# Matrix-memory queries with the weights stationary: 148 moving columns, feature-major

## The chip, the cores and the metric

The kernel runs as one program on the eight NeuronCores of one Trainium2 chip. Each core works by itself on its own tokens, with the same weights, and nothing is exchanged between cores. The metric is the device time in microseconds (us) of the slowest core. Before the change it is 624.7 us, the median of 3 runs (624.22 to 626.46).

## The reference

One layer of a streaming encoder for two groups of tokens, a prompt of 512 and a sample of 64 that continues a stream: a half-step SwiGLU feed-forward, a mixer with two kinds of heads, a second half-step feed-forward, RMS norms around each. What the change touches is the four matrix-memory heads (mLSTM) of the mixer:

```python
mq, mk, mv, mo, mi, mf, aq, akv, ar = jnp.split(h @ w_in, idx, axis=-1)   # h: normed input, 1024 wide
...
s = jnp.einsum('bthd,bshd->bhts', q, k) * d
num = jnp.einsum('bhts,bshd->bhtd', s, v) + w_carry[..., None] * jnp.einsum('bhvk,bthk->bhtv', C, q)
den = jnp.sum(s, axis=-1) + w_carry * jnp.einsum('bhk,bthk->bht', n, q)
den = jnp.maximum(jnp.abs(den), jnp.exp(-m_t))
h = jnp.moveaxis(num / den[..., None], 1, 2)
```

The queries q are `h @ w_mq`, a product of 1024 by 512, four heads of 128 features. A factor per query token multiplies both `num` and the first argument of the maximum, so the quotient stays the same if `exp(-m_t)` is multiplied by that factor too.

## The kernel before

Seven cores share the prompt and one takes the sample. Each core holds 512 token slots (`T`) in four tiles of 128, feature-major: partitions are features, columns are tokens. Of these slots the last 74 (`OWN`) are its own tokens, for which it computes queries, attention, the output projection and the second feed-forward; the other slots only yield keys, values and latents. The queries' products thus concern 74 tokens.

All big products are made from float32 operands that are split into a high part and a low part, both of type float32r: for a weight tile ScalarE copies the high part (`split_hi`, L1191) and VectorE subtracts it from the original (`split_lo`, L1196). A product is then three passes: weights high with tokens high, weights high with tokens low, weights low with tokens high (`passes`). The split input of the mixer is `H_HI` and `H_LO`, 8 feature tiles of 512 tokens each.

The weights of the mixer come as 26 chunks of up to 512 KB in a fixed order: 3 of latents, 4 of keys (`mk`), 4 of attention queries (`aq`), 4 of matrix-memory queries (`mq`), 3 of the second query projection (`uq`), 4 of output gates (`mo`), 4 of values (`mv`). There are five landing buffers (`RAW`) and five buffers for split chunks (`W_HI`, `W_LO`). SyncE issues the load of chunk c when VectorE has split chunk c - 5. ScalarE splits chunk c when PE has used up chunk c - 5. PE waits for the low part of a chunk before it multiplies with it. Every engine's program is written out by hand in one order, and semaphores are all that ties them.

`own_products` (L1318 to L1326) makes the products for own tokens: for each of the 8 feature tiles and each pass, the 74 tokens are the stationary operand and 512 weight columns move. For `mq` that is 24 matmuls into PSUM bank 7, with tokens on the partitions (74 x 512). The scores need the queries with features on the partitions. So VectorE scales bank 7 by the inverse root of each token (`own_inv`) into `MQ` (L2002), PE turns `MQ` with four transposes behind `uq` (L1434), and VectorE copies the result to `MQT` (L2008), which the keys-queries product (L1482) and `CQC` (L2039) read. Between `mq` and these transposes PE turns the attention queries (L1414), the latents (L1420) and the rotated keys (L1425) and makes `uq`; behind them it makes `mo` and then the values, `value_chunk(0)` first (L1455). The values' sums use banks 0 to 3.

The names of the trace: `PS` is PSUM, a name such as `W_HI,H_HI` lists moving and stationary operand, and `128*74 128x512` is rows by columns of the stationary operand, then the moving one. A matmul on plain float32 operands is recorded as two instructions, one on float32r operands as one: L1482 is 16 matmuls in the program and x32 in the trace.

Of the kernel before, what the change touches and what calls it, by code (L numbers as in the profile page):

```python
# [14 lines left out]
P = 128  # L15
D = 1024
KD = D // P
# [4 lines left out]
T = SEQ  # L22
TILES = T // P
HT = T // 2
OWN = -(-SEQ // PROMPT_CORES)
OWN += OWN % 2
OWN0 = T - OWN
# [5 lines left out]
MH = 4  # L33
# [10 lines left out]
MW = MH * P  # L44
MO = MH * OWN
# [8 lines left out]
F32R = mybir.dt.float32r  # L54
ACT = mybir.ActivationFunctionType
ALU = mybir.AluOpType
AX = mybir.AxisListType.X
# [102 lines left out]
def build(nc, a, outs):  # L160
    (o_y, o_kv, o_kr, o_C, o_m) = outs
    ctx = ExitStack()
    with ctx:
# [62 lines left out]
        IDENT, ONES = FILL[:, 0], FILL[:, 1]  # L226
# [12 lines left out]
        INVV = place("INVV", [P, TILES])  # L239
        EPS4 = place("EPS4", [P, 1])  # L240
        COLS = place("COLS", [P, 16])
        Q_SUM, Q_ROOT, Q_FAC, Y_INV, X2_INV, Z_INV = (COLS[0:OWN, i:i + 1] for i in range(6))

        NORMS = place("NORMS", [OWN, 3, 4])
        GC = place("GC", [P, TILES, MH])
        EMC = place("EMC", [P, MH])
        DEN = place("DEN", [P, 4, MH])
# [13 lines left out]
        r_h = Region(h_at + KD * T * 4, u_at)  # L261
        r_raw = Region(rawp_at, uf_at)
        r_u = Region(u_at, wq_at)
        H_HI = r_u("H_HI", [P, KD, T], F32R)
        H_LO = r_u("H_LO", [P, KD, T], F32R)
        vt_at = r_u.at
        VT = r_u("VT", [P, TILES, MH, VP])
        MQT = r_u("MQT", [P, MO])
# [76 lines left out]
        MQ = r_uf("MQ", [OWN, MW])  # L345
# [30 lines left out]
        PS = ctx.enter_context(nc.psum_tensor("PS", [P, 8, 512], F32))  # L376
# [906 lines left out]
        def fpost_pool(pool, p):  # L1283
# [3 lines left out]
            for dst, name in ((KR[ROPE:QKM, :], "key_mask"), (WUK[:], "w_uk"), (WUV[:], "w_uv"), (C0T[:], "state_cols")):  # L1287
# [7 lines left out]
        m = names("m", "gates", "kr", "x1_T", "x1", "ct", "cq", "cq_T", "cq_hi", "cq_lo", "gates_T", "lf", "biased", "ig", "rows", "soft",  # L1295
                  "mm", "em", "k_out", "mq", "c_T", "cf_a", "cf_d", "v_a", "v_d", "mqt", "go", "vk_T", "kt_a", "kt_d", "q_a",
                  "qr", "nb_T", "gc", "arg", "dexp", "tri", "cqc", "s_T", "wgt", "q_T", "qn_a", "qn_d", "qa_T", "qa_a", "qa_d",
                  "kw", "o_T", "os", "hn", "hm", "st_T", "st", "sc", "max", "exp", "prob", "p_T", "pt_a", "pt_d", "oc_T",
                  "oc_a", "oc_d", "at_T", "at", "mt_T", "mt_hi", "mt_lo", "filled")
# [5 lines left out]
        own_inv = INV[0:OWN, TILES:TILES + 1]  # L1305

        def streamed(pe, name, per, n, each):

            k = 0
            for i in range(sum(which[0] == name for which in CHUNK_OF)):  # L1310
                c = CHUNK[name, i]
                chunk_ready(pe, c)
                hi, lo = chunk_tiles(c, per, n)
                for j in range(per):
                    last = each(k, hi[:, j], lo[:, j])
                    k += 1
                last.then_inc(w_used, 1)

        def own_products(bank, cols, a_hi, a_lo, last_k):

            def each(k, hi, lo):
                for i, (w, x) in enumerate(passes(hi, lo, a_hi(k), a_lo(k))):
                    for b in range(hi.shape[-1] // cols):
                        last = nc.tensor.matmul(PS[0:OWN, bank + b, 0:cols], x, w[:, b * cols:(b + 1) * cols],  # L1324
                                                start=k == 0 and i == 0, stop=k == last_k and i == 2)
                return last  # L1326
            return each

        def own_hi(k):
            return H_HI[:, k, OWN0:T]  # L1330

# [13 lines left out]

        def score_bank(g):
            return 4 + g % 4

        def columns_of_heads(h):

# [2 lines left out]
        def mix_pe(pe):  # L1353
# [3 lines left out]
            for i in range(3):  # L1357
                c = CHUNK["lat", i]
                chunk_ready(pe, c)
                hi, lo = chunk_tiles(c, 3, LATW)  # L1360
# [46 lines left out]
            last.then_inc(m["x1_T"], 1)  # L1407

            pe.wait_ge(m["ig"], 1)
            streamed(pe, "mq", 2, MW, own_products(7, MW, own_hi, own_lo, KD - 1))  # L1410

            pe.wait_ge(m["cq"], 1)
            for k in range(KQ):
# [14 lines left out]

            pe.wait_ge(m["cq_lo"], 1)
            streamed(pe, "uq", 1, AH * QK, own_products(0, AH * QK // 2, lambda k: CQ_HI[:, k], lambda k: CQ_LO[:, k], KQ - 1))  # L1430

            pe.wait_ge(m["mq"], 1)
            for h in range(MH):
                last = nc.tensor.transpose(PS[:, 7, h * OWN:(h + 1) * OWN], MQ[:, h * P:(h + 1) * P], IDENT[0:OWN, 0:OWN])  # L1434
            last.then_inc(m["c_T"], 1)


            streamed(pe, "mo", 2, MW, own_products(6, MW, own_hi, own_lo, KD - 1))

# [46 lines left out]
            pe.wait_ge(m["q_a"], 1)  # L1486
            pe.wait_ge(m["cf_a"], 2)
            pe.wait_ge(m["lf"], 1)
            pe.wait_ge(m["ig"], 1)
            value_chunk(0)  # L1490

            pe.wait_ge(m["mqt"], 1)
            pe.wait_ge(m["mm"], 1)
            for h in range(MH):
                nc.tensor.matmul(PS[:, 7, h * OWN:(h + 1) * OWN], SEL[:, h, :], NM[:], start=True, stop=True)
# [422 lines left out]
        def mix_dve(dve):  # L1918
            V = nc.vector

            def step(ins):
                settle(dve, "dve", dve_step, ins)
# [57 lines left out]
                split_lo(dve, c)  # L1980
            dve.wait_ge(roots, QUERY_ROOT)
            dve.wait_ge(m["ig"], 1)
            step(V.reciprocal(Q_FAC, Q_ROOT))
            step(V.tensor_tensor(Q_FAC, Q_FAC, own_inv, ALU.mult))
            V.tensor_scalar(AQ[:], PS[0:OWN, 6, 0:QL], Q_FAC, None, ALU.mult).then_inc(m["cq"], 1)
# [13 lines left out]
            last.then_inc(m["cq_lo"], 1)  # L1999
            split_lo(dve, 18)  # L2000
            dve.wait_ge(w_used, CHUNK["mq", 3] + 1)
            V.tensor_scalar(MQ[:], PS[0:OWN, 7, :], own_inv, None, ALU.mult).then_inc(m["mq"], 1)  # L2002
            dve.wait_ge(m["c_T"], 1)
            V.tensor_copy(CF[:, 1, 0:T], PS[:, 5, :]).then_inc(m["cf_d"], 1)
            for c in range(19, 22):
                split_lo(dve, c)
            dve.wait_ge(m["c_T"], 3)
            V.tensor_copy(MQT[:], PS[:, 7, 0:MO]).then_inc(m["mqt"], 1)  # L2008
            split_lo(dve, 22)

            dve.wait_ge(m["q_a"], 1)
# [80 lines left out]
            den = OS[:, :, P:P + 1].rearrange("p h o -> p (h o)")  # L2092
            step(V.tensor_scalar(DEN[0:OWN, 0], den, -1.0, None, ALU.mult))
            step(V.tensor_tensor(DEN[0:OWN, 0], DEN[0:OWN, 0], den, ALU.max))
            step(V.tensor_tensor(DEN[0:OWN, 0], DEN[0:OWN, 0], EMC[0:OWN], ALU.max))
            step(V.reciprocal(DEN[0:OWN, 1], DEN[0:OWN, 0]))
            V.tensor_tensor(merged, OS[:, :, 0:P], by_head(DEN[0:OWN, 1]), ALU.mult).then_inc(m["hn"], 1)
            normed(2)
# [331 lines left out]
```

## Time and profile before

| | us |
|---|---|
| median of 3 runs | 624.7 |
| profiled execution, device time | 625.67 |
| span of its slowest core (core 3) | 623.6 |
| spans of the eight cores | 618.1 to 623.6 |
| PE busy, share of the span | 605.2, 97% |
| VectorE, ScalarE, GpSimd busy | 82%, 61%, 3% |

The page of the profile gives the busy time of each engine, the chain of work that ended last, and the costliest groups of instructions. A matmul's record is longer than its slot, since matmuls are pipelined: a wide float32r matmul of 512 columns has a record of about 390 ns, and the next one starts some 230 ns after it. So what a matmul costs is read from the starts, or from the chain's time over its count, not from the record. The granted clock of TensorE is 0.989 to 0.996 of full speed as a mean over the span of a core.

### The profile page before, as it was taken

Reading aid. Unit: us, or ns where it says so; the run is one execution under the profiler, and the core shown is the slowest. Engines: PE = TensorE matmul, PEld = TensorE weight load, DVE = VectorE, ACT = ScalarE, POOL = GpSimd, SP = SyncE. Lnnn points to the kernel's source line nnn. Section 1 sums busy time; section 2 is a strip of 40 time slices with the busy share of each in tenths; the row PEclk is TensorE's granted clock in tenths of the full one; section 3 lists DMA queues with packets and bytes.
Section 4 is the critical chain, followed back from the end, with each engine's and each line's share of the span. In section 5 each row is a group of like instructions: output and inputs, shape, how many; then the busy total and the mean of one; then the engine's idle time right before and its main releaser. Section 6 shows DMA issues by size and latency. Waiting matters only on the chain.

```text
span 623.6 us, 10945 instructions; the slowest of 8 cores (618.1 to 623.6 us)
## 1 busy us (share of the span) xinstructions
PE 605.2 (97%) x4150; PEld 531.1 (85%) x4150; DVE 514.3 (82%) x729; ACT 380.7 (61%) x679; POOL 19.4 (3%) x40
## 2 busy tenths in 40 slices
PE   5999999999999999999999999999999899999996
PEld 4899999999999999999989999886786576666663
DVE  2699999889999999899999989678515748999995
ACT  3467666666756555566655656487433747887874
POOL 4000000000000000000000001200002000000000
PEclk9899999999999999999999999999999899999999
DMA  7342422443342324343427430649406097999990
GB/s 215 91 119 69 136 74 79 123 131 99 106 118 86 119 86 136 85 120 84 119 69 222 170 111 30 208 146 264 173 1 219 3 299 239 300 337 344 348 326 21
DMA packets 68666, 94.00 MB, mean 151 GB/s; under 512 B 2680, under 2 KB 59059, under 8 KB 63752
## 3 DMA queue, kind: packets, MB, share of 16 engines
q1 hardware_dynamic: 67168, 90.37, 46.4%
q0 software_dynamic: 1264, 2.88, 1.7%
q8 instruction: 33, 0.54, 0.3%
q14 instruction: 17, 0.14, 0.1%
q10 hardware_dynamic: 184, 0.06, 0.0%
HBM read 92.65 MB, written 0.65 MB: 150 GB/s over the span
## 4 chain that ended last, share of the span: by engine, by line
PE 87%; DVE 5%; DMA 3%; ACT 3%; issue 1%; SPq 0%; DVEq 0%; ACTq 0%
PE PS L553 48%; PE PS L1672 10%; PE PS L1634 6%; PE PS L1455 4%; PE PS L1386 4%; PE PS L599 3%; DMA X<-in_x_cols 2%; PE PS L1339 2%; PE PS L421 2%; PE PS L1605 1%; DMA RAW<-in_w_mo 1%; PE PS L1534 1%; PE PS L1567 1%; PE PS L1324 1%; ACT W_HI L1191 1%
## 5 line engine op out<-in xcount | busy, mean ns | idle before, releaser
L553 PE MATMUL PS<-HHI,WQ_HI 128*128 128x256 f32 x560 | 158.5, 283 | 0.0
L553 PE MATMUL PS<-HLO,WQ_HI 128*128 128x256 f32 x560 | 158.5, 283 | 0.0
L553 PE MATMUL PS<-HHI,WQ_LO 128*128 128x256 f32 x560 | 158.5, 283 | 0.0
L655 ACT ACTIVATE WQ_HI<-SB 128x512 fp32r<-128x512 f32 (+1 forms) x128 | 78.4, 613 | 53.3 <-DVE SB L704 31.2
L553 PEld LDWEIGHTS PS<-HHI,WQ_HI 128*128 128x128 f32 x560 | 107.5, 192 | 0.0
L553 PEld LDWEIGHTS PS<-HLO,WQ_HI 128*128 128x128 f32 x560 | 107.5, 192 | 0.0
L553 PEld LDWEIGHTS PS<-HHI,WQ_LO 128*128 128x128 f32 x560 | 107.5, 192 | 0.0
L1196 DVE TENSOR_TENSOR W_LO<-RING,W_HI 128x1024 fp32r<-128x1024 f32 x74 | 87.9, 1218 | 9.9 <-ACT W_HI L1191 9.0
L553 PE MATMUL PS<-UHI,WQ_HI 128*128 128x256 f32 x308 | 87.8, 285 | 1.1 <-DVE ULO L777 0.5
L553 PE MATMUL PS<-ULO,WQ_HI 128*128 128x256 f32 x308 | 87.1, 283 | 0.0
L553 PE MATMUL PS<-UHI,WQ_LO 128*128 128x256 f32 x308 | 87.1, 283 | 0.0
L1191 ACT ACTIVATE W_HI<-RING 128x1024 fp32r<-128x1024 f32 x74 | 75.7, 1054 | 5.9 <-PE PS L1634 5.8
L553 PEld LDWEIGHTS PS<-UHI,WQ_HI 128*128 128x128 f32 x308 | 59.0, 192 | 2.7 <-issue 2.4
L655 ACT ACTIVATE WQ_HI<-RAWP 128x512 fp32r<-128x512 f32 (+1 forms) x96 | 58.1, 606 | 4.6 <-PE PS L553 3.2
L553 PEld LDWEIGHTS PS<-ULO,WQ_HI 128*128 128x128 f32 x308 | 59.1, 192 | 0.0
L553 PEld LDWEIGHTS PS<-UHI,WQ_LO 128*128 128x128 f32 x308 | 59.1, 192 | 0.0
L637 ACT ACTIVATE SNS<-PS 128x256 f32<-128x256 f32 x64 | 24.7, 385 | 47.3 <-PE PS L553 47.2
L690 DVE TENSOR_TENSOR WQ_LO<-SB,WQ_HI 128x1024 fp32r<-128x1024 f32 (+1 forms) x32 | 38.1, 1190 | 11.6 <-ACT WQ_HI L655 11.5
L709 DVE TENSOR_TENSOR SB<-SB,RAWP 128x512 f32<-128x512 f32 (+1 forms) x64 | 42.9, 670 | 0.6
L674 DVE TENSOR_TENSOR WQ_LO<-RAWP,WQ_HI 128x1024 fp32r<-128x1024 f32 (+1 forms) x32 | 38.0, 1186 | 0.8 <-ACT WQ_HI L655 0.7
L704 DVE TENSOR_TENSOR SB<-RAWP 128x1024 f32<-128x1024 f32 (+1 forms) x32 | 37.9, 1185 | 0.0
L683 DVE TENSOR_TENSOR WQ_LO<-SB,WQ_HI 128x1024 fp32r<-128x1024 f32 (+1 forms) x32 | 37.9, 1185 | 0.0
(367 smaller groups left out, 1172.8 us busy)
## 6 DMA issues: line engine op xcount, KB each, us to landing
RING<-in_w_gu SPq DMA_DIRECT2D x22, 1024.0 KB, 9.6
RAWP<-in_w_ff_gate SPq DMA_DIRECT2D x22, 512.0 KB, 5.6
RAWP<-in_w_ff_up SPq DMA_DIRECT2D x22, 512.0 KB, 6.8
RING<-in_w_dn SPq DMA_DIRECT2D x11, 1024.0 KB, 12.9
RAWP<-in_w_ff_down SPq DMA_DIRECT2D x8, 1024.0 KB, 6.6
RING<-in_w_out SPq DMA_DIRECT2D x4, 1024.0 KB, 7.4
RAWP<-in_w_ff_down SPq DMA_DIRECT2D x4, 768.0 KB, 5.5
X<-in_x_cols SPq DMA_DIRECT2D x4, 512.0 KB, 7.9
```

The lines of the kernel that those rows point to most:

```text
L553: last = nc.tensor.matmul(PS[:, bank, 0:HT], w, h, start=i in (P1, P7, P2) and k == 0 and s == 0, stop=k == n - 1 and s == 2, skip_group_c ...
L655: nc.scalar.activation(wide(WQ_HI[:, i], n), src, ACT.Copy).then_inc(f["w_hi"], 1)
L674: nc.vector.tensor_tensor(wides(WQ_LO[:, P2:P4 + 1:2], n), quarter[:, at_[A12]:4:at_[A22] - at_[A12]], wides(WQ_HI[:, P2:P4 + 1:2], n).bit ...
L683: nc.vector.tensor_tensor(wides(WQ_LO[:, P7:P6 + 1], n), wides(SB[:, 0:3:2], n), wides(WQ_HI[:, P7:P6 + 1], n).bitcast(F32), ALU.subtract) ...
L690: nc.vector.tensor_tensor(wides(WQ_LO[:, P5:P3 + 1:2], n), wides(SB[:, 1:4:2], n), wides(WQ_HI[:, P5:P3 + 1:2], n).bitcast(F32), ALU.subtr ...
L704: nc.vector.tensor_tensor(wides(SB[:, 0:2], n), quarter[:, 0:4:3], quarter[:, at_[A21]:at_[A21] + 1].to_broadcast([P, 2, n, P]), ALU.add). ...
L709: nc.vector.tensor_tensor(wide(SB[:, s + 1], n), wide(SB[:, s], n), quarter[:, at_[(A11, A12)[s - 1]]], ALU.add).then_inc(f["s_done"], 1)
L1191: nc.scalar.activation(W_HI[c % NSPLIT][:, 0:n], raw_slot(c), ACT.Copy).then_inc(w_hi, 1)
L1196: nc.vector.tensor_tensor(W_LO[c % NSPLIT][:, 0:n], raw_slot(c), W_HI[c % NSPLIT][:, 0:n].bitcast(F32), ALU.subtract).then_inc(w_lo, 1)
L1386: last = nc.tensor.matmul(PS[:, 4 + h % 2, :], w, x, start=k == 0 and i == 0, stop=k == KD - 1 and i == 2)
L1634: last = nc.tensor.matmul(PS[0:OWN, 6 + b, :], x, w[:, cols], start=k == 0 and i == 0, stop=k == last_k and i == 2)
L1672: last = nc.tensor.matmul(PS[0:OWN, g % 2, :], x, w, start=k == 0 and s == 0, stop=k == KD - 1 and s == 2)
```

## The change

The `mq` products swap their operands. `turned_products` takes the weights as the stationary operand, 128 features of one head at a time, and the own tokens as the moving one. `H_HI` and `H_LO` become two halves of one tile `H_BOTH`, at the same addresses, so that one matmul can move the high and the low parts of the 74 tokens, 148 columns, over the high part of the weights; a second matmul moves the 74 high columns over the low part of the weights and adds to the first 74 columns. Per feature tile and head there are thus two matmuls, 64 in all. Two heads share a bank: heads 0 and 1 lie in bank 3, heads 2 and 3 in bank 7.

The result is already feature-major, so the four transposes and the copy behind them go. VectorE adds the two groups of 74 columns in one `tensor_reduce` for each bank, straight into `MQT`. The scaling by `own_inv` is left out of the queries; instead `exp(-m_t)` is multiplied by `OWN_ROOT`, the reciprocal of `own_inv`, where the denominator's maximum is taken. As bank 3 is now read by the reduces and `value_chunk(0)` writes it, PE waits for `mqt` ahead of that chunk; before, this wait stood behind the chunk.

```diff
+        def turned_products(k, hi, lo):
+
+            for h in range(MH):
+                dst = PS[:, QUERY_BANKS[h // 2], h % 2 * 2 * OWN:(h % 2 + 1) * 2 * OWN]
+                cols = slice(h * P, (h + 1) * P)
+                nc.tensor.matmul(dst, hi[:, cols], H_BOTH[:, :, k, OWN0:T], start=k == 0 and h % 2 == 0, stop=False,
+                                 skip_group_check=True)
+                last = nc.tensor.matmul(dst[:, 0:OWN], lo[:, cols], H_HI[:, k, OWN0:T], start=False, stop=k == KD - 1,
+                                        skip_group_check=True)
+            return last
...
             pe.wait_ge(m["ig"], 1)
-            streamed(pe, "mq", 2, MW, own_products(7, MW, own_hi, own_lo, KD - 1))
+            streamed(pe, "mq", 2, MW, turned_products)
...
-            pe.wait_ge(m["mq"], 1)
-            for h in range(MH):
-                last = nc.tensor.transpose(PS[:, 7, h * OWN:(h + 1) * OWN], MQ[:, h * P:(h + 1) * P], IDENT[0:OWN, 0:OWN])
-            last.then_inc(m["c_T"], 1)
...
-            pe.wait_ge(m["ig"], 1)
+            pe.wait_ge(m["mqt"], 1)
             value_chunk(0)
-            pe.wait_ge(m["mqt"], 1)
...
+            V.reciprocal(OWN_ROOT, own_inv)
             step(V.reciprocal(Q_FAC, Q_ROOT))
...
-            V.tensor_scalar(MQ[:], PS[0:OWN, 7, :], own_inv, None, ALU.mult).then_inc(m["mq"], 1)
+            for b, bank in enumerate(QUERY_BANKS):
+                parts = PS[:, bank, 0:4 * OWN].rearrange("p (h s n) -> p h n s", h=2, s=2)
+                last = V.tensor_reduce(MQT[:, 2 * b * OWN:2 * (b + 1) * OWN].rearrange("p (h n) -> p h n", n=OWN), parts, AX,
+                                       ALU.add)
+            last.then_inc(m["mqt"], 1)
...
-            dve.wait_ge(m["c_T"], 3)
-            V.tensor_copy(MQT[:], PS[:, 7, 0:MO]).then_inc(m["mqt"], 1)
...
-            step(V.tensor_tensor(DEN[0:OWN, 0], DEN[0:OWN, 0], EMC[0:OWN], ALU.max))
+            step(V.scalar_tensor_tensor(out=DEN[0:OWN, 0], in0=EMC[0:OWN], scalar=OWN_ROOT, in1=DEN[0:OWN, 0], op0=ALU.mult,
+                                        op1=ALU.max))
```

On PE, the end of the `mq` products and what follows. In these listings the output's shape stands last, and the numbers behind names only tell buffers apart. Before:

```order
L1324 MATMUL PS<-W_HI_111,H_HI 74x512
L1324 MATMUL PS<-W_HI_111,H_LO 74x512
L1324 MATMUL PS<-W_LO_112,H_HI 74x512
L1414 MATMUL PS<-FILL,AQ 128x74 x3
L1420 MATMUL PS<-FILL,CT 128x128 x8
L1425 MATMUL PS<-FILL,KROT 32x128 x4
```

The same place after the change:

```order
L1334 MATMUL PS<-H_BOTH,W_HI_110 128x148
L1336 MATMUL PS<-H_BOTH,W_LO_111 128x74
L1427 MATMUL PS<-FILL,AQ 128x74 x3
L1433 MATMUL PS<-FILL,CT 128x128 x8
L1438 MATMUL PS<-FILL,KROT 32x128 x4
```

The three wide matmuls of a feature tile have become four pairs of narrow ones, of which the last pair is shown; what follows has kept its order.

On PE, the end of `uq` and the start of `mo`. Before:

```order
L1324 MATMUL PS<-W_HI_107,CQ_HI 74x384 x2
L1324 MATMUL PS<-W_HI_107,CQ_LO 74x384 x2
L1324 MATMUL PS<-W_LO_108,CQ_HI 74x384 x2
L1434 MATMUL PS<-FILL,MQ 128x74 x4
L1324 MATMUL PS<-W_HI_109,H_HI 74x512
```

The same place after the change:

```order
L1324 MATMUL PS<-W_HI_106,CQ_HI 74x384 x2
L1324 MATMUL PS<-W_HI_106,CQ_LO 74x384 x2
L1324 MATMUL PS<-W_LO_107,CQ_HI 74x384 x2
L1324 MATMUL PS<-W_HI_108,H_BOTH 74x512 x2
L1324 MATMUL PS<-W_LO_109,H_BOTH 74x512
```

The four transposes of `MQ` are gone. The high and low parts of the tokens now bear one name, so two rows of `mo` read as one with x2.

On VectorE, from the attention queries' low part to the first values chunk. Before:

```order
L1997 SCALAR_TENSOR_TENSOR CQ_LO<-PS,GCOLS,CQ_HI 128x74 x3
L1196 TENSOR_TENSOR W_LO_110<-RAW_116,W_HI_109 128x1024
L2002 TENSOR_SCALAR MQ<-PS,INV 74x512
L2004 COPY CF<-PS 128x512
L1196 TENSOR_TENSOR W_LO_112<-RAW_117,W_HI_111 128x1024
L1196 TENSOR_TENSOR W_LO_104<-RAW_113,W_HI_103 128x1024
L1196 TENSOR_TENSOR W_LO_106<-RAW_114,W_HI_105 128x1024
L2008 COPY MQT<-PS 128x296
L1196 TENSOR_TENSOR W_LO_108<-RAW_115,W_HI_107 128x1024
```

The same place after the change:

```order
L2004 SCALAR_TENSOR_TENSOR CQ_LO<-PS,GCOLS,CQ_HI 128x74 x3
L1196 TENSOR_TENSOR W_LO_109<-RAW_115,W_HI_108 128x1024
L2011 TENSOR_REDUCE MQT<-PS 128x148 x2
L2015 COPY CF<-PS 128x512
L1196 TENSOR_TENSOR W_LO_111<-RAW_116,W_HI_110 128x1024
L1196 TENSOR_TENSOR W_LO_103<-RAW_112,W_HI_102 128x1024
L1196 TENSOR_TENSOR W_LO_105<-RAW_113,W_HI_104 128x1024
L1196 TENSOR_TENSOR W_LO_107<-RAW_114,W_HI_106 128x1024
```

Two reduces stand where `MQ` was scaled, and the copy to `MQT` is gone from between the splits of the last `mo` chunk and the first `mv` chunk.

## Rows read from the trace of the kernel before

**Rows 1.** The page: busy time, and the chain that ended last by engine.
```profile
PE 605.2 (97%) x4150; PEld 531.1 (85%) x4150; DVE 514.3 (82%) x729; ACT 380.7 (61%) x679; POOL 19.4 (3%) x40
...
PE 87%; DVE 5%; DMA 3%; ACT 3%; issue 1%; SPq 0%; DVEq 0%; ACTq 0%
```

**Rows 2.** Spans and granted TensorE clock of the cores.
```profile
core 2: 623.2 us, clock 0.989
core 3: 623.6 us, clock 0.990
```

**Rows 3.** Timeline of PE, core 3, 412 to 470: start, length, matmuls, idle before.
```profile
420.94 0.47 PE L1324 MATMUL PS<-W_HI,H_HI 128*74 128x512 f32 x1
...
426.58 0.36 PE L1414 MATMUL PS<-FILL,AQ 74*128 74x74 f32 x3
...
428.51 0.57 PE L1324 MATMUL PS<-W_HI,CQ_HI 128*74 128x384 f32 x2 [0.27 <-DVE CQ_LO L1997]
...
431.70 0.42 PE L1434 MATMUL PS<-FILL,MQ 74*128 74x74 f32 x4
431.92 0.43 PE L1324 MATMUL PS<-W_HI,H_HI 128*74 128x512 f32 x1
...
437.95 0.47 PE L1455 MATMUL PS<-W_HI,H_HI 128*128 128x512 f32 x1 [0.28 <-DVE W_LO L1196]
```

**Rows 4.** Timeline of PE, core 2, 415 to 452: the query transposes and the next small block.
```profile
430.31 0.42 PE L1434 MATMUL PS<-FILL,MQ 74*128 74x74 f32 x4
...
441.62 1.11 PE L1495 MATMUL PS<-NM,SEL 4*128 4x74 f32 x8
```

**Rows 5.** Chain that ended last, 380 to 520: start, us, what.
```profile
405.17 10.91 PE PS L1386 x48
...
425.87 7.78 DMA RAW<-in_w_mo
...
436.58 1.24 DVE W_LO L1196
...
457.06 2.01 PE PS L1472 x16
...
461.82 3.53 PE PS L1482 x32
...
479.13 0.89 PE PS L1558 x8
...
492.50 5.16 PE PS L1567 x32
```

**Rows 6.** Same chain, 102 to 210: first half-step FFN.
```profile
101.90 108.20 PE PS L553 x901
```

**Rows 7.** Weight loads by shape, 380 to 520: count, busy, mean ns.
```profile
L1455 PEld LDWEIGHTS PS<-W_HI,H_LO 128*128 128x128 f32 x32 | 6.0, 188 | 1.1
...
L1324 PEld LDWEIGHTS PS<-W_HI,H_LO 128*74 128x74 f32 x24 | 3.4, 143 | 1.4
```

**Rows 8.** Timeline of DVE, core 3, 404 to 462.
```profile
429.84 0.74 DVE L2002 TENSOR_SCALAR MQ<-PS,INV 74x512 f32<-74x512 f32 x1
...
435.91 0.46 DVE L2008 COPY MQT<-PS 128x296 f32<-128x296 f32 x1
436.58 1.23 DVE L1196 TENSOR_TENSOR W_LO<-RAW,W_HI 128x1024 fp32r<-128x1024 f32 x1 [0.21 <-ACT W_HI L1191]
```

**Rows 9.** Timeline of ACT, core 3, 408 to 462.
```profile
433.68 1.06 ACT L1191 ACTIVATE W_HI<-RAW 128x1024 fp32r<-128x1024 f32 x1 [0.37 <-DMA RAW<-in_w_mo]
...
435.49 1.07 ACT L1191 ACTIVATE W_HI<-RAW 128x1024 fp32r<-128x1024 f32 x1
```

**Rows 10.** What PE waited for, core 3, 380 to 624: total, times, longest.
```profile
PE PS L1584 <- ACT PROB L1795: 1.6, 1, 1.6
```

**Rows 11.** Stretches of core 3: busy time, PEclk, DMA share, GB/s.
```profile
426.60:432.00 5.40, 5.13 (x39) 4.25 (x38) 4.68 (x11) 3.58 (x7) 1.11 (x2) 1.00 0.98 282
...
492.00:495.00 3.00, 3.00 (x17) 3.00 (x18) 2.48 (x9) 3.00 (x9) 0.00 (x0) 0.52 0.02 5
```

More of the change, by code:

```diff
@@ L241, in build @@
         COLS = place("COLS", [P, 16])
-        Q_SUM, Q_ROOT, Q_FAC, Y_INV, X2_INV, Z_INV = (COLS[0:OWN, i:i + 1] for i in range(6))
+        Q_SUM, Q_ROOT, Q_FAC, Y_INV, X2_INV, Z_INV, OWN_ROOT = (COLS[0:OWN, i:i + 1] for i in range(7))
         NORMS = place("NORMS", [OWN, 3, 4])
@@ L263, in build @@
         r_u = Region(u_at, wq_at)
-        H_HI = r_u("H_HI", [P, KD, T], F32R)
-        H_LO = r_u("H_LO", [P, KD, T], F32R)
+        H_BOTH = r_u("H_BOTH", [P, 2, KD, T], F32R)
+        H_HI, H_LO = H_BOTH[:, 0], H_BOTH[:, 1]
         vt_at = r_u.at
@@ L1347, in score_bank @@
             return 4 + g % 4
+        QUERY_BANKS = (3, 7)
         def columns_of_heads(h):
```

## Prediction

> **What bounds the kernel now.** I read the page first: PE is busy for 97% of the span, and 87% of the chain that ended last is PE's own work [rows 1]. The reader is to see that the time is the sum of PE's slots plus a few waits. The cores' spans come next: core 3 ends last, core 2 is 0.4 us behind [rows 2]. So both have to be followed; what helps core 3 alone is worth 0.4 us at most.
>
> Then the timeline of PE around the change [rows 3]. The 24 wide `mq` matmuls take 426.58 - 420.94 = 5.64 us with nothing idle. After them come the small transposes, a wait of 0.27 for `CQ_LO`, `uq`, the four query transposes (431.70 to 431.92, 0.22 us), `mo`, and a wait of 0.28 for the low part of the first values chunk. In the waits of PE from there to the end only one of size is left, 1.6 us ahead of the transposes of `MERGED` [rows 10]. So from 438 on PE is behind nothing but itself: a delay at 438 arrives in full at the end, and so would a gain.
>
> The 0.28 is the end of the weight stream. The chain passes from the load of a `mo` chunk (425.87, 7.78 us) to the split of the first values chunk, which ends at 436.58 + 1.24 = 437.82 [rows 5]. ScalarE stood idle for that load until 433.68 and then split, evacuated and split again [rows 9], while the DMA engines were 98% busy from 426.6 to 432 [rows 11]. On core 3, PE therefore cannot start the values before 437.8 however fast `mq` is. Core 2 has no such wait: from its query transposes to the next small block it needs 441.62 - 430.31 = 11.31 us [rows 4], core 3 437.95 + 5.70 - 431.70 = 11.95 [rows 3, 5].
>
> **The change, part by part.** The 24 wide matmuls go, and 64 narrow ones come: 32 that move 148 columns and 32 that move 74, each behind a load of 128 stationary columns. I need the slot of a narrow float32r matmul, and no row shows one. Two things can set it.
>
> The stream of moving columns. With 512 columns a slot is 10.91/48 = 227.3 ns [rows 5], with 256 it is 108.20/901 = 120.1 ns [rows 6]. That is 0.419 ns per column and 12.9 ns that are fixed. For 148 columns the stream alone would allow 74.9 ns, for 74 columns 43.9 ns.
>
> The weight load. A load of 128 columns has a record of 188 ns, one of 74 columns 143 ns [rows 7]; the difference is 0.83 ns per column, so 128 columns occupy the loader for about 107 ns. L1482 shows what happens when the stream is shorter than that: 128 stationary and 74 moving columns, plain float32, 3.53/32 = 110.3 ns a slot [rows 5]. The stream of plain float32 can't be the reason. L1472 needs 2.01/16 = 125.6 ns for 148 columns, L1558 0.89/8 = 111 ns for 130 columns over only 74 stationary ones [rows 5]; by this slope 74 columns would stream in some 65 ns. So a stationary operand of 128 columns sets a floor of 110 ns. The nearest float32r row, 256 moving columns, is 120.1 ns.
>
> The slot of the new matmuls is then between 110.3 ns (the load, hidden as under L1482) and 120.1 ns (the 12.9 ns of float32r come on top of the load). Both rows are equally near, so I take the middle, 115.2 ns. 64 x 0.1152 = 7.37 us, 1.73 us more than 5.64. The ends give 7.06 (+1.42) and 7.69 (+2.05). The columns that are saved are worth nothing, since the loads set the pace; 24 loads of 74 columns have become 64 of 128.
>
> The four transposes go: -0.22 us [rows 3].
>
> The wait of 0.28 at the values goes on core 3, since PE comes later than the stream. For that the stream must not be late too. Its loads are issued when VectorE has split older chunks. The four `mo` loads and the first `mv` load are released by splits of `mq` and `uq` chunks, which need buffers that PE frees while it works on `aq` and the first `mq` chunks. A `mq` chunk takes 7.37/4 = 1.84 us instead of 1.41, so the first is free 0.43 us later. That is below what ScalarE spends on its evacuations in between, and the DMA queue is full then. What comes later is the `CQ_HI` and `CQ_LO` work, by 1.73 us, and the splits queued behind it on VectorE. VectorE then splits the first values chunk back to back with the chunks before, until about 437.9 by my count, instead of 437.82; PE comes at 439.2. So the cover is some 1.3 us. The wait for `CQ_LO` stays at 0.27, since both ends of it move together.
>
> VectorE: scaling `MQ` took 0.74 us [rows 8] and goes. Two reduces of 296 columns in, 148 out, come; the nearest row is the copy of 296 columns, 0.46 us [rows 8]. Together 0.9 us, so +0.2 us at this place, ahead of the copy to `CF` and the split of the second `mo` chunk. At worst the reduces cost their 0.9 us a second time, still under the cover of 1.3. The copy to `MQT` (0.46 us, [rows 8]) goes, right ahead of the split that ends the stream. The new reciprocal (74x1) stands ahead of `AQ`, which PE needs only after `mq`, 5 us later; nothing. The fused scale-and-maximum of 74x4 replaces a plain maximum in the denominator's chain: between 0 and +0.1 us; I take 0.
>
> The wait for `mqt` now stands ahead of `value_chunk(0)`. The reduces end at about 432.5 and PE comes at 439, so it costs nothing. If it did, all of PE's work behind it would wait, and with it the splits' buffers.
>
> Sum for core 3: +1.73 - 0.22 - 0.28 = +1.23, span 624.8. For core 2, without the wait: +1.73 - 0.22 = +1.51, span 624.7. The ends: +0.92 and +1.55 on core 3, +1.20 and +1.83 on core 2. The profiled execution took 625.67 us, 2.07 more than its span and 1.0 above the median of the runs. It becomes 626.9, and the median **625.9**.
>
> One loss may shift. Behind the 1.6 us wait, the granted clock of core 3 was 0.52 from 492 to 495 [rows 11], close to its level of 1.2 GHz. L1567 took 5.16/32 = 161 ns a slot, where L1558 has 111 for the same 130 columns at full clock [rows 5]; 32 x 50 ns = 1.6 us. If the whole program lies 1.2 us later, this loss may be gone or begin earlier. I take it as unchanged and put 1.6 us either way into the range.
>
> **The rivals.** First: the weight loads are hidden entirely and the stream sets the slot. Then `mq` takes 32 x (74.9 + 43.9) ns = 3.80 us, 1.84 less. For it speaks that in all of PE's wide products the loads cost nothing visible; against it L1482. With the transposes PE would be 2.06 us early at `mo`, and core 3 would lose it again at the weight stream, which ends at 437.8. The kernel then stays at **624.7**, or 0.1 below. The Trainium skill, TensorE: Matmul & The Clock Gate, section Back-to-back issue gap, gives an isolated matmul N/2.4 + 2.5 ns, which would be 32 x (64.2 + 33.3) ns = 3.12 us and end at the same stream; by that rule, an estimate, no loss could come of the narrow form.
>
> Second, on the slower side: a load isn't hidden beside a short stream, and load and stream add up. The place is each of the 64 slots, the price 107 + 74.9 and 107 + 43.9 ns, so 32 x 332.8 ns = 10.65 us, +5.01, and net of 0.50 it makes **629.2**. It decides for slower by over 0.5% from a slot of about 145 ns on. Against it: 256 columns over 128 take 120.1 ns, not the sum of load and stream, 214 [rows 6], and L1482 stays at 110. For it: no float32r row with so short a stream. The Trainium skill, the same page, section The mechanism of Part 3, has loads overlap running matmuls only where the row groups differ. Here they are all the same, so this rule would make the sum just named; the trace does not agree with it at 256 columns.
>
> Third: a narrow float32r matmul costs what a plain float32 one does. That is two records each, 2 x 125.6 and 2 x 110.3 ns [rows 5], 32 x 472 ns = 15.1 us, +9.46, net +9.0: **633.7**. Only the absence of narrow float32r rows speaks for it.
>
> **How the numbers follow.** Forecast 0.76, loads hidden 0.07, loads added 0.09, as plain float32 0.05, something else 0.03. The forecast's own range, with its ends and the clock, is 624.1 to 627.7. The range for the time goes from 624.1, which holds the first rival, to 629.3, which holds the second; the third and the rest, 0.08, are left out. Faster by over 0.5% (3.1 us, about what a measurement of this kernel can tell from no change) is left to chance, 0.02. Slower comes of the second and third rival and a share of the rest, 0.16. Within 0.5%: 0.82.
>
> **What would show it.** In the changed profile, the slots of the new matmuls: 110 to 120 ns for 148 columns and for 74 alike. If 74 columns have a shorter slot than 148, the stream counts and the step on the weight load is wrong; if they are 150 or 180 ns, load and stream add up. The weight loads' row on PE should be without gaps through `mq`. PE's wait of 0.28 ahead of the values must be gone on core 3; if it's there, the stream came later too. The share of 1.6 us around 492 tells whether the clock has moved. The prediction is wrong if the stretch from the transposes of `X` to the values grows by less than 0.9 or by more than 1.9 us.

## The result, and the profile after

The changed kernel takes 627.55 us, the median of 8 runs (625.95 to 628.88); in the same comparison the kernel before takes 625.63 (8 runs, 624.22 to 626.56). The medians differ by 1.9 us. The ratio is 1.0029 with a 95% interval from 1.0017 to 1.0040: slower by 1.8 us, with an interval from 1.1 to 2.5. Some executions, of the kernel before too, show a lower clock on two or more cores and take 2 to 11% longer; the ratios leave them out. A second comparison on another occasion gave 1.0033 (1.0015 to 1.0050). The change costs about 0.3%, and that is clear of noise, though within the 0.5% that I had called no change.

The page of the changed kernel (its slowest core is core 4, where it was core 3 before), its busy times and the chain by engine, against [rows 1]:

```profile
PE 607.5 (97%) x4186; PEld 536.0 (86%) x4186; DVE 513.8 (82%) x730; ACT 380.9 (61%) x679; POOL 19.4 (3%) x40
...
PE 90%; DVE 4%; ACT 2%; DMA 2%; issue 1%; SPq 0%; DVEq 0%; ACTq 0%
```

PE is busy 2.3 us longer, and its share of the chain rose from 87% to 90%: on the slowest core nothing of the chain goes through the weight stream any more. The spans of three of its cores, against [rows 2]:

```profile
core 2: 622.7 us, clock 0.993
core 3: 624.1 us, clock 0.993
core 4: 625.3 us, clock 0.988
```

Spans alone can't be compared core by core. They hold where a core comes out of the first feed-forward, which differed by 3.4 us between the cores of this run and as much in before, and a loss of clock behind the states (the block over `VT` and `KW`, L1567 in the kernel before), which differed by up to 2.8. So I compare stretches that repeat. Here is PE's timeline on core 3 from the transposes of `X` to the small block with `SEL`, as [rows 3] shows it of before (start, length, matmuls, idle before):

```profile
421.07 1.04 PE L1419 MATMUL PS<-FILL,X 128*74 128x128 f32 x8
421.86 0.32 PE L1334 MATMUL PS<-H_BOTH,W_HI 128*128 128x148 f32 x1
422.02 0.24 PE L1336 MATMUL PS<-H_BOTH,W_LO 128*128 128x74 f32 x1
422.09 0.32 PE L1334 MATMUL PS<-H_BOTH,W_HI 128*128 128x148 f32 x1
...
428.94 0.24 PE L1336 MATMUL PS<-H_BOTH,W_LO 128*128 128x74 f32 x1
429.01 0.41 PE L1427 MATMUL PS<-FILL,AQ 74*128 74x74 f32 x3
...
430.99 0.58 PE L1324 MATMUL PS<-W_HI,CQ_HI 128*74 128x384 f32 x2 [0.26 <-DVE CQ_LO L2004]
...
434.19 0.63 PE L1324 MATMUL PS<-W_HI,H_BOTH 128*74 128x512 f32 x2
...
439.74 0.62 PE L1462 MATMUL PS<-W_HI,H_BOTH 128*128 128x512 f32 x2
...
445.29 1.11 PE L1501 MATMUL PS<-NM,SEL 4*128 4x74 f32 x8
```

The matmul that moves 148 columns starts at 421.86, its partner with 74 columns at 422.02, the next pair at 422.09. The starts suggest 150 and 70 ns, yet what repeats is the pair. 64 matmuls fill 429.01 - 421.86 = 7.15 us, which is 111.7 ns a slot. `uq`, `mo` and the values follow; the wait of 0.28 ahead of the values is gone, and the one of 0.27 for `CQ_LO` is 0.26. The same 7.15 us as a stretch (busy time and count of PE, of its weight loads, of VectorE, ScalarE and GpSimd, then the clock and the DMA share):

```profile
421.86:429.01 7.15, 7.15 (x68) 7.15 (x65) 5.56 (x12) 4.60 (x8) 0.57 (x2) 1.00 0.92 249
```

The records of the weight loads fill all of it, at full clock. Of the kernel before, core 3, two starts that [rows 3] do not show are needed below, the transposes of `X` and the last `mo` matmul ahead of the values:

```profile
420.14 1.04 PE L1406 MATMUL PS<-FILL,X 128*74 128x128 f32 x8
...
437.27 0.40 PE L1324 MATMUL PS<-W_LO,H_HI 128*74 128x512 f32 x1
```

Two further rows of the changed kernel matter, both on VectorE, core 3. The first is the fused scale-and-maximum in the denominator's chain:

```profile
486.18 0.22 DVE L2104 SCALAR_TENSOR_TENSOR DEN<-EMC,COLS,DEN 74x4 f32<-74x4 f32 x1
```

The second is `SCALED`, 100 us behind the change, in the chain between the end of the output projection and `X2`:

```profile
520.35 0.15 DVE L2158 TENSOR_SCALAR NORMS<-NORMS 74x1 f32<-74x1 f32 x1 [0.48 <-ACT YS L1864]
520.73 1.29 DVE L2159 TENSOR_TENSOR SCALED<-PS,MIX_POST 74x512 f32<-74x512 f32 x2 [0.24 <-issue]
```

Between `NORMS` and `SCALED` VectorE stands 0.24 us with no reason that the profile shows.

A table of the stretches, all cores of each profiled run, worked out as differences of the starts of PE's first matmul of each block, in us. The columns: transposes of `X` to transposes of `AQ` (this holds the queries, and 0.79 of the transposes of `X`); from there to the block with `SEL`; to the transposes of `MERGED`; from the states to the transposes of `X2`, the lowest value of the run, on a core that lost nothing to the clock.

```
run                      X to AQ        AQ to SEL                  to MERGED   states to X2
before                   6.43 to 6.44   16.43 to 16.52; 16.65,     48.35       28.65
                                        16.86, 17.01 on 3 cores
changed (2 runs)         7.93 to 7.94   16.27 to 16.29             48.41       28.91
wide_moving              8.20           16.25                      48.41       28.93
narrow_stationary        5.22           16.73 to 18.76             48.41       28.92
three_narrow             15.51 to 18.38 17.06 to 19.56             48.42;      28.92
                                                                   55.36 on 4
three_wide               11.54          16.25                      48.41       28.92
scaled_on_scalar         7.94           16.28                      48.35       28.90
filler                   7.73           16.44                      48.35       28.62
turned_in_the_wait (2)   6.43           16.22; 17.53, 18.00        48.35       28.62
                                        on 2 of 16 cores
before_one_more          6.43           16.44; 16.86 on 1 core     48.35       28.90
after_four_more          7.94           16.28                      48.41       28.62
```

So the change puts onto every core: +1.51 for the queries, -0.16 for the transposes (16.44 to 16.28), +0.06 in the denominator's chain, +0.27 in the chain to `X2` (0.26 to 0.29 by the lowest values of the table). That is +1.68 us. The three cores that had waited for the weight stream got part of it back, core 3 most: 17.01 - 16.44 = 0.57 us. The medians of the timed runs say 1.9 and 2.1, with intervals that hold 1.68.

### The profile page after: what moved, and what is told of

Same layout as the page of the kernel before. It is cut to its first block, busy times and chain, and to the rows that moved or that the text cites. A ratio compares the mean times of both kernels' runs of the same rounds, so it can differ in the third digit from the quotient of the medians.

```text
span 625.3 us, 11017 instructions; the slowest of 8 cores (622.1 to 625.3 us)
## 1 busy us (share of the span) xinstructions
PE 607.5 (97%) x4186; PEld 536.0 (86%) x4186; DVE 513.8 (82%) x730; ACT 380.9 (61%) x679; POOL 19.4 (3%) x40
## 4 chain that ended last, share of the span: by engine, by line
PE 90%; DVE 4%; ACT 2%; DMA 2%; issue 1%; SPq 0%; DVEq 0%; ACTq 0%
PE PS L553 48%; PE PS L1678 10%; PE PS L1640 6%; PE PS L1462 4%; PE PS L1399 4%; PE PS L599 3%; PE PS L1324 2%; PE PS L1350 2%; PE PS L421 2%; DMA X<-in_x_cols 2%; PE PS L1611 1%; PE PS L1573 1%; PE PS L1540 1%; PE PS L1334 1%; PE PS L1564 1%
```

## The experiments

Theory: a stationary operand of 128 columns takes the loader 110 ns, whatever moves over it, and on a core without a wait for the weight stream each microsecond of PE ends in the time. Rivals: the moving columns count too; narrow float32r matmuls have a price of their own; the delay is swallowed, and the loss is elsewhere. The expectations stand as they were put on record. A variant for which no ratio is given was run once, for its trace, and only its stretches are read.

**wide_moving: more columns over the same loads.**

```diff
-nc.tensor.matmul(dst, hi[:, cols], H_BOTH[:, :, k, OWN0:T], ...)
-last = nc.tensor.matmul(dst[:, 0:OWN], lo[:, cols], H_HI[:, k, OWN0:T], ...)
+nc.tensor.matmul(dst, hi[:, cols], H_BOTH[:, :, k, T - P:T], ...)
+last = nc.tensor.matmul(dst[:, 0:P], lo[:, cols], H_HI[:, k, T - P:T], ...)
```

> The changed kernel, but each matrix-memory query matmul moves more columns over the same 128 stationary ones: 256 in place of 148, 128 in place of 74 (the last 128 tokens, of which the reduces take the last 74). If the weight load sets the slot, a pair costs 120 + 110 = 230 ns in place of 221, and the 32 pairs 7.4 us in place of 7.15. If the moving columns count beside the load (load and stream add, or a fixed part and the stream), 162 more columns at 0.42 ns add 68 ns to a pair: 289 ns, 9.2 us. If narrow float32r matmuls had a penalty of their own that ends at 256 columns, the pair would fall below 221 ns.

PE's timeline on core 3:

```profile
419.75 0.36 PE L1334 MATMUL PS<-H_BOTH,W_HI 128*128 128x256 f32 x1
419.95 0.22 PE L1336 MATMUL PS<-H_BOTH,W_LO 128*128 128x128 f32 x1
420.01 0.33 PE L1334 MATMUL PS<-H_BOTH,W_HI 128*128 128x256 f32 x1
...
427.16 0.38 PE L1427 MATMUL PS<-FILL,AQ 74*128 74x74 f32 x3
```

A pair now moves 384 columns in place of 222 and takes (427.16 - 419.75)/32 = 231.6 ns in place of 223.4. The 162 further columns cost 8 ns, where they would have cost 68 if they counted. The 256-column matmul just passes the load (120 ns by [rows 6]), and that is the 8 ns. Over 128 stationary columns, moving columns are nearly free below 256, and there is no penalty for narrow matmuls.

**narrow_stationary: fewer stationary columns under the same stream.**

```diff
-cols = slice(h * P, (h + 1) * P)
+cols = slice(h * P, h * P + OWN)
```

The outputs become `dst[0:OWN]` and `dst[0:OWN, 0:OWN]` to match.

> The changed kernel with only the first 74 of the 128 features of each head computed by the query matmuls (the other 54 are left out): the same 64 matmuls, 148 and 74 moving columns, but 74 stationary ones. If the load of 128 columns sets the slot, it falls to the larger of stream and a load of 74 (about 65 ns): 75 + 65 = 140 ns a pair, 4.5 us in all in place of 7.15. If a fixed cost per narrow matmul sets it, the pair stays at 221 ns, 7.15 us.

PE's timeline on core 0, first query matmul, transposes of `AQ`, `uq`, first values chunk:

```profile
418.62 0.31 PE L1334 MATMUL PS<-H_BOTH,W_HI 128*74 128x148 f32 x1
...
423.05 0.39 PE L1427 MATMUL PS<-FILL,AQ 74*128 74x74 f32 x3
...
425.47 0.58 PE L1324 MATMUL PS<-W_HI,CQ_HI 128*74 128x384 f32 x2 [0.72 <-DVE CQ_LO L2004]
...
436.19 0.70 PE L1462 MATMUL PS<-W_HI,H_BOTH 128*128 128x512 f32 x2 [1.82 <-DVE W_LO L1196]
```

The 64 matmuls take 423.05 - 418.62 = 4.43 us, 138 ns a pair (140 was expected). The load sets the slot. The rest of the fence shows what a faster query block is worth: PE was 2.7 us earlier than in the changed kernel, waited 0.72 for `CQ_LO` in place of 0.26, and then 1.82 for the low part of the first values chunk. The stretch up to `SEL` grew to between 16.7 and 18.8 us. From the transposes of `X` to `SEL` the cores needed 21.95 to 23.98 us, before 22.87 to 23.45. Five cores (0, 1, 2, 5, 6) took longer than they did before the change and three took less: most of the gain went back to the weight stream, on five cores more than all of it.

**three_narrow and three_wide: 96 loads in place of 64.**

```diff
-nc.tensor.matmul(dst, hi[:, cols], H_BOTH[:, :, k, OWN0:T], ...)
+nc.tensor.matmul(dst[:, 0:OWN], hi[:, cols], H_HI[:, k, OWN0:T], ...)
+nc.tensor.matmul(dst[:, OWN:2 * OWN], hi[:, cols], H_LO[:, k, OWN0:T], ...)
 last = nc.tensor.matmul(dst[:, 0:OWN], lo[:, cols], H_HI[:, k, OWN0:T], ...)
```

In three_wide each of the three moves 128 columns (`T - P:T`) and the outputs are 128 wide.

> The changed kernel with the 148 moving columns taken apart: three matmuls of 74 columns per head and feature tile, high over high, low over high, high over low; 96 loads and the same 222 columns. If the load sets the slot: 96 x 0.1106 = 10.6 us for the queries, 3.5 us more than 7.15, and all of it in the time. If the columns set it, 7.2 to 7.6 us.

> As three_narrow, 96 matmuls over 128 stationary columns, but each moves 128 columns in place of 74. The slot stays at the load's 111 ns, so the queries take 10.7 us and the stretch with them and the transposes of X 11.5 us, if the granted clock holds at 1.00. Theory: three_narrow took 15.5 to 18.4 us because the clock fell to 0.50 some 5 us into a block whose slots move few columns; moving 128 columns in the same slots keeps it at 1.00. Rival: the clock falls for the count of matmuls or loads, and this kernel falls too, to 15 us or more.

three_narrow missed its 10.6 us: the stretch took 15.5 to 18.4 us, and the one run 653.9 us. Stretches of core 0 (the columns as above, PEclk and DMA share are the last two but one):

```profile
419.00:422.00 3.00, 3.00 (x28) 2.90 (x26) 2.75 (x7) 2.42 (x6) 0.00 (x0) 1.00 0.82 192
422.00:425.00 3.00, 3.00 (x22) 3.00 (x21) 2.55 (x3) 1.93 (x3) 0.00 (x0) 0.72 0.93 273
425.00:430.00 5.00, 5.00 (x25) 5.00 (x25) 1.35 (x5) 0.85 (x1) 0.00 (x0) 0.50 0.87 279
430.00:435.00 5.00, 5.00 (x26) 5.00 (x25) 0.04 (x1) 0.00 (x0) 1.11 (x2) 0.50 0.44 127
```

From 419 to 422 there are 28 matmuls in 3 us (107 ns each; the first are the end of the transposes) and the clock is 1.00. Then the granted clock falls to 0.50, the lower of TensorE's two levels (1.2 GHz), though PE is busy in every stretch. All eight cores fell so, and the 0.50 lasted beyond the block: the stretch from the transposes of `AQ` to `SEL`, 16.28 us in the changed kernel, took 17.06 to 19.56. Beside it three_wide, core 0:

```profile
420.00:425.00 5.00, 5.00 (x48) 5.00 (x46) 4.30 (x8) 4.35 (x8) 0.00 (x0) 1.00 0.82 255
425.00:430.00 5.00, 5.00 (x48) 5.00 (x46) 1.82 (x5) 0.84 (x1) 1.11 (x2) 1.00 0.88 286
```

The same loads, the same slots of 112 ns, 128 moving columns in place of 74, and the clock stays at 1.00. Its stretch is 11.54 us as expected; (11.54 - 0.79)/96 = 112 ns. So the count of loads and matmuls alone does not bring the clock down; the two kernels differ in what moves over the same loads. Each was run once, and no further run narrowed it. The changed kernel moves 148 and 74 in turn and kept 1.00 through the queries in both of its profiles.

Four cores of three_narrow also had a lower clock long after the block. The spans of two cores:

```profile
core 0: 633.7 us, clock 0.979
...
core 2: 650.4 us, clock 0.939
```

Cores 2 to 5 were granted 0.81 from 445 to 605 us and ended 16 to 22 us behind the others; the stretch to `MERGED` took them 55.36 us in place of 48.41. That the narrow block caused this is not shown: it is one run, and in one execution of the kernel before (648.46 us) cores 2 and 3 had a mean clock of 0.92 without any narrow block. So the 653.9 us are no price of the block; the stretch of 15.5 to 18.4 us is.

**filler: the delay without the change.**

```diff
 streamed(pe, "mq", 2, MW, own_products(7, MW, own_hi, own_lo, KD - 1))
+keep_busy(3, 3)
```

> The kernel before with nothing changed but three filler matmuls on PE behind the matrix-memory queries (results unused), some 1.3 us. Theory: a delay of PE here comes through in full on a core without a wait for the weight stream: the stretch from the transposes of X to the small block with SEL grows by 1.3 us on these, by 0.6 to 1.0 on the others, and the time by 1.0 to 1.3 us, about what the changed kernel loses. Rival: the delay is swallowed by slack behind it (within 0.3 us of before), and the changed kernel's loss has another source.

PE's timeline on core 0: transposes of `X`, the filler, transposes of `AQ`, the block with `SEL`:

```profile
419.61 1.04 PE L1406 MATMUL PS<-FILL,X 128*74 128x128 f32 x8
...
426.04 1.46 PE L444 MATMUL PS<-FILL 128*128 128x256 f32 x6
427.34 0.36 PE L1415 MATMUL PS<-FILL,AQ 74*128 74x74 f32 x3
...
443.78 1.11 PE L1496 MATMUL PS<-NM,SEL 4*128 4x74 f32 x8
```

The filler takes 1.30 us, the stretch behind it is 16.44 on every core, and the later stretches are as before. From the transposes of `X` to `SEL` every core needs 24.17 us, 1.30 more than a core without the wait for the weight stream needed before (22.87), and 0.72, 0.88 and 1.09 more than the three that had it (0.6 to 1.0 was expected). Timed in 12 runs: 1.0020 (1.0007 to 1.0034), 1.25 us. A delay at this place comes through in full in the stretches, and the time agrees within its interval. The interval is too wide to say from times how much more the changed kernel loses; that comes from the stretches.

**scaled_on_scalar: the denominator's factor at no cost.**

```diff
-nc.scalar.activation(EMC[0:OWN], PS[0:OWN, 7, MO:MO + MH], ACT.Copy)
+nc.scalar.activation(EMC[0:OWN], PS[0:OWN, 7, MO:MO + MH], ACT.Copy, scale=OWN_ROOT)
```

with the plain `tensor_tensor` maximum restored on VectorE.

> The changed kernel with exp(-m) scaled by OWN_ROOT where ScalarE copies it out of PSUM anyway, and the plain maximum back in the denominator's chain. If the fused scale-and-maximum is what made the stretch from the small block with SEL to the transposes of MERGED 0.06 us longer (48.35 to 48.41 us), it is back at 48.35. If the stretch grew for another reason (the place of the wait for mqt, other names), it stays at 48.41. The query matmuls stay at 7.15 us either way, and the time within the spread of its runs.

The maximum on VectorE, core 3:

```profile
485.43 0.16 DVE L2104 TENSOR_TENSOR DEN<-DEN,EMC 74x4 f32<-74x4 f32 x1
```

0.16 us in place of 0.22, and the stretch is back at 48.35 on all eight cores. The 0.06 us are the fused instruction.

**before_one_more and after_four_more: the gap on VectorE.** The changed kernel's states-to-`X2` stretch is 0.27 us longer, and nothing in it was changed.

```diff
# before_one_more, in the kernel before
+V.reciprocal(OWN_ROOT, own_inv)
 step(V.reciprocal(Q_FAC, Q_ROOT))
# after_four_more, in the changed kernel
 V.reciprocal(OWN_ROOT, own_inv)
+for i in range(4):
+    V.tensor_copy(COLS[0:OWN, 8 + i:9 + i], own_inv)
```

> The kernel before with one more tiny VectorE instruction, the reciprocal OWN_ROOT = 1/own_inv of the changed kernel (unused here). In all three builds of the changed kernel VectorE stands 0.24 us without a reason that the profile shows between NORMS and SCALED, 100 us behind the change; in all of before it does not. Theory: the gap hangs on where an instruction lies in VectorE's stream, not on what the change computes; then one instruction more may bring the gap into the kernel before (stretch from the states to the transposes of X2 28.92 in place of 28.65 us at full clock). Rival: the gap is bound to the changed data or names; then 28.65 stays. A stay would not settle it alone, a gap would.

> The changed kernel with four more tiny VectorE copies behind the reciprocal, off the path (74x1 each, unused). If the 0.24 us gap hangs on the place in VectorE's instruction stream, it moves four instructions up, into the splits ahead of NORMS that wait for nothing on the path, and the stretch from the states to the transposes of X2 is 28.65 us at full clock in place of 28.92. If the gap belongs to what the change computes, 28.92 stays. The stretch with the queries stays at 7.94.

VectorE on core 0 of before_one_more:

```profile
516.80 0.15 DVE L2149 TENSOR_SCALAR NORMS<-NORMS 74x1 f32<-74x1 f32 x1 [0.49 <-ACT YS L1858]
517.18 1.28 DVE L2150 TENSOR_TENSOR SCALED<-PS,MIX_POST 74x512 f32<-74x512 f32 x2 [0.24 <-issue]
```

VectorE on core 0 of after_four_more:

```profile
520.74 0.15 DVE L2160 TENSOR_SCALAR NORMS<-NORMS 74x1 f32<-74x1 f32 x1 [0.49 <-ACT YS L1864]
520.81 1.27 DVE L2161 TENSOR_TENSOR SCALED<-PS,MIX_POST 74x512 f32<-74x512 f32 x2
```

One unused instruction 100 us earlier brings the gap into the kernel before, four more take it out of the changed one (28.90 and 28.62 us in the table). It is so on all eight cores of each: from the second transposes of `MERGED` to those of `X2` they need 10.08 to 10.14 us with the gap and 9.80 to 9.84 without. The gap therefore does not come of the data or of the work. It comes and goes with the count of instructions ahead of it in VectorE's stream. What makes it is not shown by any row here.

**after_again.** The changed kernel once more, in 5 rounds beside filler.

> The changed kernel once more, against the kernel before on this chip. Theory: PE has 1.35 us more work ahead of the values (1.51 for the narrow matmuls, less 0.16 for the transposes), 0.06 us in the denominator's chain, and on a core that waited for the weight stream 0.3 to 0.7 us of it are given back. So +0.8 to +1.4 us, ratio 1.0013 to 1.0023. Rival: something outside the mixer grew as well, since the first measurement said +1.9: then +1.9 again, and the feed-forward before the mixer ends later on all cores in the profile.

1.0033 (1.0015 to 1.0050), 2.1 us. The forecast of 0.8 to 1.4 fell short; it left out the 0.27 us of the gap. The rival came closer with its 1.9, but named the feed-forward ahead of the mixer as its cause, and its sign did not come on all cores. PE reached the transposes of `X` at 416.7 to 421.2 us in this run and at 416.7 to 420.1 in the one of before; over all profiled runs the mean is 418.7 with the change and without it. From there on the stretches give 1.68.

**turned_in_the_wait: a version of the kernel before.** The transposes of `MQ` go into PE's wait for `CQ_LO`, and VectorE scales `MQ` ahead of `NM`, `MM` and `CQ_LO`.

```diff
+pe.wait_ge(m["mq"], 1)
+for h in range(MH):
+    last = nc.tensor.transpose(PS[:, 7, ...], MQ[:, ...], IDENT[0:OWN, 0:OWN])
+last.then_inc(m["c_T"], 1)
 pe.wait_ge(m["cq_lo"], 1)
 streamed(pe, "uq", ...)
-# the same four lines, from here
```

> The kernel before with the four query transposes moved from behind uq into PE's wait for CQ_LO ahead of uq; VectorE scales MQ first and makes NM and MM after CQ_LO. Theory: the transposes (0.22 us) fill a wait of 0.27 that PE has anyway, so the stretch from the transposes of X to the small block with SEL falls by 0.2 us on cores without the wait for the weight stream and by nothing on the others: 0.0 to -0.2 us in the time, which cannot be told from no change. Rival: scaling MQ first makes CQ_LO late by more than the wait, and the stretch grows by 0.1 to 0.5 us.

> The kernel before with the query transposes in the wait for CQ_LO, once more, to tell its gain from none. Theory: 0.22 us less on the cores whose weight stream is early, nothing on the others, so a ratio between 0.9995 and 1.0000 if nothing else plays a part. Rival: the first measurement's 0.9989 (0.7 us less) is real and something more is gained, as by the end of the stream or the clock behind the states.

PE on core 1: transposes of `X`, of `AQ`, and the block with `SEL`, with no wait between them:

```profile
417.92 1.04 PE L1406 MATMUL PS<-FILL,X 128*74 128x128 f32 x8
...
424.36 0.36 PE L1414 MATMUL PS<-FILL,AQ 74*128 74x74 f32 x3
...
440.58 1.11 PE L1495 MATMUL PS<-NM,SEL 4*128 4x74 f32 x8
```

The stretch fell from 16.44 to 16.22 on 14 of 16 cores. On core 0 of the first run it was 17.53, since PE waited for `MQ`, which now stands behind the splits on VectorE that wait for weights (on core 4 of the second run, with 18.00, PE waited 1.1 us for a split of `mo` weights):

```profile
PE PS L1431 <- DVE MQ L1990: 1.0, 1, 1.0
```

Timed twice in 12 runs each: 0.9989 (0.9979 to 1.0000) and 0.9992 (0.9980 to 1.0004). It beats the changed kernel; against the kernel before it is at best 0.1% faster, and the second interval holds 1.

## Why the prediction held, and where it missed

The forecast was 625.9 us in a range of 624.1 to 629.3, and 0.82 for a change within 0.5%. 627.55 lies in the range. Of the 1.65 us between forecast and median, 0.9 is the reference: I worked from a median of 624.7 of 3 runs, and 8 runs gave 625.63. The rest is the increase itself, forecast as 1.2 and found as 1.9 by the medians, 1.68 by the stretches. The 1.2 was that of core 3, whose wait ended; for a core without a wait the prediction had +1.51, and that this lies near 1.68 is in part luck: the main term was 0.22 too large, and three terms of 0.06, 0.06 and 0.27 were missing. Step by step:

- **The slot of a narrow matmul.** Forecast 115.2 ns, the middle of 110.3 and 120.1; found 111.7. The mechanism was right, the term was sized 0.22 us too high (+1.73 forecast, +1.51 found). What failed is the step that called both rows equally near. At 111.7 ns, the 12.9 ns of a float32r stream do not come on top of the load. L1482, where the load set the slot too, was the nearer row, although it is plain float32 [rows 5]. Read from the starts, one of the prediction's signs spoke against it: 74 columns seem to have a shorter slot than 148 (70 against 150 ns). The variants answer this: 128 columns show 60 ns as the second of a pair in wide_moving and 112 in three_wide, so a single start is no measure of the columns.
- **The four transposes.** -0.22 forecast, -0.16 found. The 0.22 went in full, but the transposes of `AQ`, which now stand behind narrow matmuls, take 0.25 us in place of 0.20 until the next block starts. Why is not shown.
- **The weight stream on core 3.** The wait of 0.28 went, and core 3 got 0.57 back in all, so its net was 17.01 + 6.44 to 16.28 + 7.94, +0.77 before the later terms. The term of 0.28 was too small, because idle time is counted from the end of a record, and a wide matmul's record (0.40) is 0.17 longer than its slot (0.23). The last `mo` matmul started at 437.27 and the values at 437.95: 0.68 less the slot of 0.23 is a delay of 0.45. The rest, about 0.1, lies in the values' stretch behind the wait (5.64 us to `SEL`, 5.53 on core 0). The prediction had the size in hand, as 11.95 against 11.31 us (the first is 11.89 by the starts). So its last sign was met on this core: from the transposes of `X` to the values it took 17.81 us before and 18.67 after, +0.86, below the bound of 0.9. On the other seven cores it grew by 1.04 to 1.33. This did not matter for the time: the slowest core was another one.
- **VectorE.** The two reduces took 0.83 us (0.9 was forecast), and the splits behind them ran back to back:

```profile
432.32 0.83 DVE L2011 TENSOR_REDUCE MQT<-PS 128x148 f32<-128x296 f32 x2
...
433.67 4.62 DVE L1196 TENSOR_TENSOR W_LO<-RAW,W_HI 128x1024 fp32r<-128x1024 f32 x4
```

  The third and fourth of these are the last `mo` chunk and the first values chunk, done at 438.29 (437.9 was my count); PE came at 439.74. The cover of 1.3 us was 1.45.
- **The wait for `mqt`** cost nothing, as the reduces ended at 433.15.
- **The denominator's chain.** "Between 0 and +0.1 us; I take 0": 0.06 was found and traced to the instruction.
- **The sum lacked a term.** +0.27 us came from the gap ahead of `SCALED`. No step had it, since I costed only the places that the diff touches. The premise behind this, that from 438 on PE is behind nothing but itself, was too strong: ahead of the transposes of `MERGED` and of `X2` PE waits for chains on VectorE and ScalarE, and both late terms came in there. The 0.27 is larger than the error of the main term and of the other sign.
- **The clock behind the states.** 1.6 us either way was allowed. The cores lost between nothing and 2.8 us there, before and after: 28.65 to 31.43 us before, 28.91 to 31.72 in two profiles of the changed one. I found no pattern in which core loses; the slowest core of each of these three profiles is one that did. Over 1 us was lost by 7 of 8 cores before and by 11 of 16 with the change, so nothing says that the change made it more frequent.

Of the rivals, loads hidden entirely fell with narrow_stationary and wide_moving; load and stream added fell with 111.7 ns, where it asked for 166. By the rule of the Trainium skill (TensorE: Matmul & The Clock Gate, The mechanism of Part 3) that loads overlap running matmuls only where the row groups differ, the second rival would have held; the trace disagrees: all row groups are alike, and a pair takes 223.4 ns where two loads and two streams add up to 332.8. A narrow matmul at the price of plain float32 (236 ns a slot) fell as well. The first rival was right in one point: narrow_stationary gave its gain back at the weight stream.

## What to carry to other kernels

When operands are swapped to save moving columns, count the loads first: a stationary operand of 128 columns sets a floor of 112 ns here, so 24 matmuls of 512 columns (5.64 us) beat 64 that move 148 and 74 (7.15 us), although these move barely more than half as many columns. Look for the price at the rows with the shortest stream over a full stationary operand, whatever their type. And compare a small change by stretches between landmarks on every core: four terms from 0.06 to 1.51 us could be told apart there, while spans of the same kernel spread by 5. Read a wait from the starts: behind a wide matmul the idle time shown was 0.28 us and the delay 0.45.

## What the runs showed of the hardware that I had not expected

In a block of 96 matmuls that each moved 74 columns the granted clock fell to 0.50 on all eight cores while PE was never idle; the same block with 128 moving columns held 1.00 and was 4 to 7 us shorter (11.54 against 15.5 to 18.4 us). Each was run once. An instruction more or less on VectorE, 100 us ahead and off the path, moved a gap of 0.24 us into or out of the chain that sets the end. The recorded starts of two matmuls in one pair, 150 and 70 ns apart, are not the cost of either; the 223.4 ns of the pair are.
